# Expert tile tables computed on GpSimd instead of VectorE, with three weight conversions moved ahead

## What was changed

The eleven VectorE instructions that make the tables are taken out of its stream. GpSimd makes the same tables with fifteen instructions, after it has issued the first gather and before it prepares the second. Its sum over the 16 experts is made by halving, and comparisons are a subtraction and a test against zero. The three weight conversions `low(0, 2, 3)`, `low(0, 3, 4)` and `low(1, 0, 1)` stand in their place on VectorE, where before only the first of them stood. The readers of the tables wait for a semaphore of GpSimd.

```diff
@@ GpSimd
             pool.wait_ge(first_index, 1)
             gather()
+            G = nc.gpsimd
+            def tile_tables():
+                pool.wait_ge(tincl_ready, 1)
+                step(G.tensor_tensor(tcmp[:], iota_row[:, 0:33].unsqueeze(2).to_broadcast([P, 33, NE]),
+                                     tincl[:].unsqueeze(1).to_broadcast([P, 33, NE]), ALU.subtract))
+                step(G.tensor_scalar(tcmp[:], tcmp[:], 0.0, None, ALU.is_ge))
+                for w in (8, 4, 2):
+                    step(G.tensor_tensor(tcmp[:, :, 0:w], tcmp[:, :, 0:w], tcmp[:, :, w:2 * w], ALU.add))
+                step(G.tensor_tensor(texp[:], tcmp[:, :, 0], tcmp[:, :, 1], ALU.add))
+                step(G.tensor_copy(texp_i[:], texp[:]))
+                step(G.tensor_tensor(tchg[:, 0:32], texp[:, 1:33], texp[:, 0:32], ALU.subtract))
+                step(G.tensor_scalar(tchg[:, 0:32], tchg[:, 0:32], 0.0, None, ALU.is_gt))
+                step(G.tensor_copy(tfirst_i[:, 1:32], tchg[:, 0:31]))
+                step(G.tensor_scalar(texp[:, 0:32], texp[:, 0:32], float(NE - 1), None, ALU.is_lt))
+                step(G.tensor_tensor(tchg[:, 0:32], tchg[:, 0:32], texp[:, 0:32], ALU.mult))
+                step(G.tensor_copy(tlast_i[:], tchg[:, 0:32]))
+                step(G.tensor_copy(tiles_i[:, 0:1], tincl[:, NE - 1:NE]))
+                G.tensor_scalar(tiles_i[:, 1:2], tincl[:, NE - 1:NE], -1.0, None, ALU.add).then_inc(tiles_ready, 1)
+            tile_tables()
             pool.wait_ge(lists_ready, 1)
...
-            pool.wait_ge(lists_ready, 2)
+            pool.wait_ge(tiles_ready, 1)
@@ VectorE
-            step(V.tensor_tensor_scan(tincl[:], ones[:, 0:NE], ntile[:], 0.0, ALU.mult, ALU.add))
+            V.tensor_tensor_scan(tincl[:], ones[:, 0:NE], ntile[:], 0.0, ALU.mult, ALU.add).then_inc(tincl_ready, 1)
+            dve.wait_ge(tincl_ready, 1)
...
-            step(V.tensor_tensor(tcmp[:], iota_row[:, 0:33].unsqueeze(2).to_broadcast([P, 33, NE]),
-                                 tincl[:].unsqueeze(1).to_broadcast([P, 33, NE]), ALU.is_ge))
-            step(V.tensor_reduce(out=texp[:], in_=tcmp[:], axis=AX.X, op=ALU.add))
-            step(V.tensor_copy(texp_i[:], texp[:]))
...
-            step(V.tensor_copy(tlast_i[:], tchg[:, 0:32]))
-            step(V.tensor_copy(tiles_i[:, 0:1], tincl[:, NE - 1:NE]))
             low(0, 2, 3)
+            low(0, 3, 4)
+            low(1, 0, 1)
             dve.wait_ge(list_mm, 2)
             step(V.tensor_copy(lgate[:], ps[:, 5, 0:32]))
             step(V.tensor_tensor(lgate[:], lgate[:], ps[:, 5, 32:64], ALU.add))
-            V.tensor_scalar(tiles_i[:, 1:2], tincl[:, NE - 1:NE], -1.0, None, ALU.add).then_inc(lists_ready, 1)
...
             x_low_halves(1)
-            low(0, 3, 4)
-            for j in range(3):
-                for c in range(NC if j == 0 else 0, NC):
-                    low(j, c, c + 1)
+            for c in range(1, NC):
+                low(1, c, c + 1)
+            for c in range(NC):
+                low(2, c, c + 1)
             hidden(0)
             x_low_halves(2)
+            dve.wait_ge(tiles_ready, 1)
@@ TensorE and ScalarE, ahead of the loop
-            lists_ready, 2
+            tiles_ready, 1
```

More of the change, by code:

```diff
@@ L341, in build_block @@
         lists_ready = sem("lists_ready")
+        tincl_ready = sem("tincl_ready")
+        tiles_ready = sem("tiles_ready")
         we_landed = [[sem(f"we_landed{j}_{i}") for i in range(NC)] for j in range(3)]
@@ L919, in _ @@
             x_evac_halves(2)
-            act.wait_ge(lists_ready, 2)
+            act.wait_ge(tiles_ready, 1)
             nt = act.value_load(tiles_i[0:1, 0:1], min_val=NE, max_val=MAX_TILES)
@@ L1676, in _ @@
             rows_transposed_halves()
-            pe.wait_ge(lists_ready, 2)
+            pe.wait_ge(tiles_ready, 1)
             nt = pe.value_load(tiles_i[0:1, 0:1], min_val=NE, max_val=MAX_TILES)
```

## The computation

```python
h = h + jnp.concatenate([y_lru.astype(h.dtype), y_att], axis=-1) @ w_out[l]
hn2 = rms_norm(h, norm2_g[l]).reshape(B * S, D)
h = h + hier_moe(hn2, ...)
...
p_group = jax.nn.softmax(xf @ w_rg.astype(f32) + b_rg.astype(f32), axis=-1)
g_gate, g_idx = lax.top_k(p_group, 1)
...
sel = jnp.take_along_axis(e_logits, g_idx[:, :, None], axis=1)[:, 0]
e_w, e_idx = lax.top_k(jax.nn.softmax(sel, axis=-1), TOP_K_IN_GROUP)
...
for e in range(N_EXPERTS):
    hid = jax.nn.silu(xt @ w_g[e]) * (xt @ w_u[e])
    y = y + dense_gates[:, e:e + 1] * (hid @ w_d[e]).astype(f32)
```

## The kernel as it stood

| what | value |
|---|---|
| median of three runs | 985.29 us (982.76 to 987.43) |
| the profiled execution, own time | 981.41 us |
| its span in the trace | 979.4 us |
| TensorE busy | 926.3 us, 95% |
| VectorE busy | 631.0 us, 64% |
| ScalarE busy | 527.1 us, 54% |
| GpSimd busy | 116.1 us, 12% |

### Its profile

The page is one execution under the profiler, slowest core; times in us unless marked ns, Lnnn a source line. Parts: engine busy times, 40 slices in busy tenths (PEclk is TensorE's granted clock), DMA queues, the critical chain, the costliest instruction groups (busy, mean ns, idle before and its releaser), DMA issues.

```text
span 979.4 us, 13576 instructions
## 1 busy us (share of the span) xinstructions
PE 926.3 (95%) x4511; PEld 760.6 (78%) x4512; DVE 631.0 (64%) x862; ACT 527.1 (54%) x768; POOL 116.1 (12%) x164
## 2 busy tenths in 40 slices
PE   4999999999999987999999999999999999999993
PEld 3877767776878876888888788888888888888882
DVE  6655557889749998333249665756576667767541
ACT  7366655333148887322243466656565656666531
POOL 1000000111200110200000121111211111211111
PEclk8999999999999998999997999999999999999998
DMA  8211111447849700443255697979899797979923
GB/s 253 65 44 44 44 43 57 127 129 187 224 128 243 159 2 1 172 151 110 106 203 202 201 364 223 343 247 322 278 287 352 236 360 219 359 237 339 284 44 43
DMA packets 92437, 181.87 MB, mean 186 GB/s; under 512 B 13765, under 2 KB 34290, under 8 KB 92402
## 3 DMA queue, kind: packets, MB, share of 16 engines
q1 hardware_dynamic: 82498, 146.80, 45.3%
q0 software_dynamic: 9904, 34.61, 14.2%
HBM read 150.98 MB, written 30.41 MB: 185 GB/s over the span
## 4 chain that ended last, share of the span: by engine, by line
PE 75%; DVE 12%; ACT 7%; issue 3%; DMA 2%; POOL 0%; SPq 0%; DVEq 0%; ACTq 0%; POOLq 0%
PE ps L1663 40%; PE ps L1396 10%; PE ps L1493 9%; PE ps L1477 5%; DVE rt L1064 4%; PE ps L1634 2%; ACT pr L834 2%; PE ps L1571 1%; DVE pr L1129 1%; PE ps L1527 1%; PE ps L1444 1%; PE ps L1670 1%; PE ps L1510 1%; DVE st_lo L1068 1%; PE ps L1541 1%
## 5 line engine op out<-in xcount | busy, mean ns | idle before, releaser
L1180 DVE TENSOR_TENSOR wlo<-raw,whi 128x1024 fp32r<-128x1024 f32 x192 | 225.3, 1221 | 49.8 <-ACT whi L880 47.3
L880 ACT ACTIVATE whi<-raw 128x1024 fp32r<-128x1024 f32 x192 | 196.0, 1056 | 34.4 <-PE ps L1663 24.1
L1663 PE MATMUL ps<-whi,xTh 128*128 128x512 f32 x384 | 153.6, 400 | 1.7 <-DVE xTl L1340 1.7
L1663 PE MATMUL ps<-whi,xTl 128*128 128x512 f32 x384 | 150.9, 393 | 0.0
L1663 PE MATMUL ps<-wlo,xTh 128*128 128x512 f32 x384 | 149.5, 389 | 0.0
L1396 PE MATMUL ps<-hnTh,wih 128*128 128x512 f32 x256 | 108.9, 425 | 0.0
L1396 PE MATMUL ps<-hnTl,wih 128*128 128x512 f32 x256 | 101.4, 396 | 0.0
L1396 PE MATMUL ps<-hnTh,wil 128*128 128x512 f32 x256 | 101.4, 396 | 0.0
L1663 PEld LDWEIGHTS ps<-whi,xTl 128*128 128x128 f32 x384 | 72.1, 188 | 17.0
L1663 PEld LDWEIGHTS ps<-whi,xTh 128*128 128x128 f32 x384 | 72.2, 188 | 16.1 <-issue 1.9
L1663 PEld LDWEIGHTS ps<-wlo,xTh 128*128 128x128 f32 x384 | 72.2, 188 | 15.2
(11 more groups left out here) (297 smaller groups left out, 1621.8 us busy)
## 6 DMA issues: line engine op xcount, KB each, us to landing
raw<-in_w_expert_gate SPq DMA_DIRECT2D x64, 512.0 KB, 5.5
raw<-in_w_expert_up SPq DMA_DIRECT2D x64, 512.0 KB, 6.0
raw<-in_w_expert_down SPq DMA_DIRECT2D x64, 512.0 KB, 10.4
wraw<-in_w_in SPq DMA_DIRECT2D x20, 512.0 KB, 4.7
qk_rows<-st_hi POOLq DMA_DIRECT2D x16, 256.0 KB, 2.4
qk_rows<-st_lo POOLq DMA_DIRECT2D x16, 256.0 KB, 3.4
qs<-qk_rows SPq DMA_DIRECT2D x8, 512.0 KB, 10.0
kh<-qk_rows SPq DMA_DIRECT2D x8, 512.0 KB, 11.9
```

The lines of the kernel that those rows point to most:

```text
L880: A(whi[NC * j + c][:].rearrange("p k n -> p (k n)"), raw[:, j, c, :], ACT.Copy).then_inc(hi_ready[j], 1)
L1180: V.tensor_tensor(wlo[NC * j + c][:].rearrange("p k n -> p (k n)"), raw[:, j, c, :], whi[NC * j + c][:].rearrange("p k n -> p (k n)").bitc ...
L1663: last = mm_(ps[:, bank, :], lhs[a][:, n, :], rhs, start=(n == 0 and a == 0 and w is whi), stop=(n == (KD, KD, KE)[j] - 1 and a == 1))
```

## Forecast, written ahead of the run

Around tile 0 the first gather and then TensorE, not VectorE, were taken to set the end. Zero gain on the path plus 0.2 us for reloads: 985.3 + 0.2 = 985.5 us, range 982.7 to 988.3.

## Measured

The edit hardly moved the run time (+0.42%).

| | before | after |
|---|---|---|
| median | 983.6 us (20 runs, 981.62 to 988.41) | 988.5 us (20 runs, 986.0 to 991.12) |
| the profiled execution, own time | 981.41 us | 988.65 us |
| its span | 979.4 us | 986.6 us |
| GpSimd busy | 116.1 us | 130.2 us |
| VectorE busy | 631.0 us | 630.8 us |

The ratio of after to before is 1.0042, with an interval from 1.003 to 1.0053: the kernel became slower by about 4 us (4.9 us between the two medians).

The account below looks back on a forecast made before the run.

Parts of the forecast that it names:

- the half per cent that was called likeliest: Whole kernel: the time stays within 0.5% of before, chance 0.91; faster by over 0.5% 0.03, slower by over 0.5% 0.06.
- the slack: Before tile 1: the second gather lands near 539.5, needed at 542.11 when tile 0's products end, about 2.5 us left.
- The 3.07 us of tables on VectorE lie beside the path: Around tile 0, first gather then TensorE set the end, so removing VectorE's 3.07 us from 524.10 to 527.17 gains zero.
- VectorE is ready 0.8 us sooner and still waits for ScalarE: Before tile 0's row split: two more conversions, about 1.15 us each, replace the tables; ScalarE still releases the split.
- The tables take 9.5 us, an estimate, and end near 534: GpSimd, from about 524.5: subtraction 2.9 us, halving 2.7 us, ten small instructions 2.5 us among the parts; 9.5 us in all.
- Reloads of weight buffers that are freed earlier may touch the first gather, 0.2 us: Earlier conversions free raw weight buffers about 3 us earlier; reloads may touch the first gather's tail, adding 0.2 us.
- The strongest way to slower: Small GpSimd instructions cost 1.663 us each, fifteen take 25 us, second gather lands near 555, kernel takes about 998 us.
- The conversions moved ahead would have been ready in time anyhow: Weight conversions around tile 0: moving them earlier gains zero, since the matrix products already ran without a wait.

## Afterwards

### Why the prediction was right about the size and wrong about the way

The forecast was 985.5 us, practically no change, with 982.7 to 988.3 as the range. Measured were 988.5 us after and 983.6 us before, a ratio of 1.0042 (1.003 to 1.0053). That is within the half per cent that was called likeliest, but the kernel is slower beyond its uncertainty, and the median lies just above the range. For the change itself 0.2 us were forecast and about 4 us measured. That the size held is in part luck: the second gather landed over 5 us later than forecast, and only because the slack took up part of that, in a kernel of 984 us, did the miss stay under half a per cent.

The main cause: the second gather, which brings the rows of tile 1, is issued by GpSimd behind its fifteen table instructions, at 540.95 us instead of 530.48, and its rows land at 545.23, behind the end of tile 0's products at 543.9. The tables end so late because VectorE's weight conversions (each a subtraction of two SBUF tensors of 1024 elements) run beside them. Two runs show the gather's part. With that gather issued after the seventh table instruction, and all else as in the changed kernel, the kernel took 984.25 us against 984.03 before. With the tables left on VectorE and only the gather held back, to 544.06, it took 989.74 us against 984.03. A third shows the conversions' part: with the seven behind the split of tile 0's rows replaced by memsets, so that the lower parts of these weights are left out, it took 984.07 us against 984.03.

Point by point:

- *The 3.07 us of tables on VectorE lie beside the path.* This held as far as 0.2% can tell: no time was gained by taking them off. With the tables on GpSimd and the gather issued between them the ratio was 1.0006 (0.999 to 1.0021).
- *VectorE is ready 0.8 us sooner and still waits for ScalarE.* This failed. Beside GpSimd's large table instructions one `lval` product took 2.12 us instead of 0.42 and three conversions 4.46 us instead of 3.5; no run takes the tables away from beside these conversions, so that GpSimd caused it is read from the overlap. VectorE came late to its part of the split of tile 0's rows, at 531.11, and finished it at 532.4 instead of 531.0. The loss up to there is about 0.9 us, as 0.5 of these 1.4 us had been lost before this stage.
- *The tables take 9.5 us, an estimate, and end near 534; the gather lands at 539.5 with 2.5 us to spare.* This is the step that failed with consequence: they took 15.6 us and ended at 540.5, and the gather landed at 545.23. The sizes of undisturbed instructions were near or below the estimate: 1.09 us for the subtraction (2.9 was taken), 1.60 us for the test (1.4), 1.65 us for the three halvings when VectorE left room (2.7), and 0.19 to 0.31 us for small ones (0.25). But the last seven took 0.99 to 1.24 us each, 7.6 us together, and the halvings 3.58 us. The forecast priced GpSimd as if it were alone, though VectorE runs ten conversions in the same stretch, three and then seven in a row.
- *Reloads of weight buffers that are freed earlier may touch the first gather, 0.2 us.* The reloads came earlier (issued from 530.78 instead of 533.31), but the first gather took 4.4 us in both traces. It took 5.3 us in the execution with only the second gather held back, where the conversions keep their old order, so that size varies without them.
- *The strongest way to slower is a second gather that lands too late, with every small instruction at 1.66 us, at a time of about 998 us.* The late gather was the right way, its reason and size were not: small instructions are cheap by themselves. With VectorE's seven conversions replaced by memsets, they took 0.19 to 0.31 us.
- *The conversions moved ahead would have been ready in time anyhow.* True, but what they stand beside was not asked. With the tables on GpSimd and the conversions in their old places the kernel took 983.7 us against 983.27, a ratio of 1.0022 (1.0008 to 1.0036). In that trace VectorE idles for about 2 us while GpSimd works, and the gather is issued at 535.26. So in that execution the gather is late only with the move; the times alone don't settle how much of the loss the move makes, as the interval overlaps that of the changed kernel.

The mutual hold-up is stated in the Trainium skill, page "SBUF — State Buffer", section "SBUF: two separate sides": VectorE and GpSimd share a pair of ports as an exclusive lock, and a VectorE operation with two SBUF inputs takes it against a GpSimd operation that reads SBUF. The traces agree: small GpSimd instructions took 0.99 to 1.24 us beside the conversions, 0.19 to 0.31 us beside memsets, which have no input, and 0.22 to 0.24 us beside the row split, one of whose inputs is in PSUM. By the page's words the one that starts first keeps the pair for its instruction, and the other waits. Two measurements are not as simple as that. A one-element cast took 3.28 us, over the ends of two conversions, so the one waiting need not get the next turn. And beside GpSimd's test of 1.60 us, a conversion that started 0.12 us behind it is recorded with 1.64 us, 0.4 us more than its usual 1.22, and not 1.5 us more.

What stays open is the share of the clock. In the profiled execution the granted clock fell to 0.50 just behind 547, within the second of two idle stretches of 1.35 and 1.72 us, and stayed there until nearly 554, and 24 matmuls took 8.46 us instead of 5.79. With six calls for small matmuls filling most of the first stretch it stayed at 1.00 and they took 5.79 us, but the ratio was 1.0039 (1.0027 to 1.0052), not distinguishable from 1.0042. Over whole spans the mean granted clock was under 0.98 in 12 of 20 executions of the changed kernel, and in 7 of the 41 executions of the kernel before that were timed beside the experiments. The other eight of the changed kernel still took 986.0 to 990.2 us, so a low mean clock isn't the whole of the loss.

### What to carry to other kernels

Work moved to GpSimd has to be priced against what VectorE does in the same microseconds: beside a run of VectorE conversions with two SBUF inputs, each small GpSimd instruction took about as long as one of them (1.0 to 1.2 us here, instead of 0.25), and once much longer (3.28 us). Put the DMA that the next tile needs ahead of such work in GpSimd's order: here that brought the loss from about 4 us to one that can't be told from nothing (ratio 1.0006, 0.999 to 1.0021). Be wary of filling the idle time of VectorE that GpSimd's work was to run in. The slack of 2.5 us was found with prices of an engine alone, and the tables then took 6.1 us more than their estimate.

### What was not expected of the hardware

- The same GpSimd product of 32 elements took 1.01 us beside VectorE's conversions and 0.25 us beside memsets.
- A GpSimd cast of one element took 3.28 us among back-to-back VectorE conversions of 1.15 us, and 0.18 us behind them.
- The hold-up seems to go both ways: three VectorE conversions took 4.46 us beside GpSimd's large instructions, 3.5 us elsewhere.
- With TensorE idle for 1.35 us and again for 1.72 us, 1.1 us of transposes between them, the granted clock fell to half for nearly 7 us; with the first stretch cut to 0.47 us the clock stayed up.
